# Key and query convolution of the output blocks, tap by tap on VectorE

### What does this kernel compute?

```python
D_MODEL = 1024; BATCH = 4; SEQ = 8192
DN_HEADS = 4; DN_HEAD_DIM = 128; CONV_K_QKV = 4

def causal_depthwise_conv(u, w):
    k = w.shape[0]
    s = u.shape[1]
    up = jnp.pad(u, ((0, 0), (k - 1, 0), (0, 0)))
    out = up[:, 0:s] * w[0]
    for j in range(1, k):
        out = out + up[:, j:j + s] * w[j]
    return out

    h = adaln(x, g_norm_mix[layer], shift_m, scale_m)
    p = h @ w_in[layer]
    gate_b, gate_c, h_conv, q, k, v, z, a, bt = jnp.split(p, split_at, axis=-1)
    ...
    qkv = jax.nn.silu(causal_depthwise_conv(jnp.concatenate([q, k, v], axis=-1), conv_w_qkv[layer]))
    q, k, v = jnp.split(qkv, [DN_QK, 2 * DN_QK], axis=-1)
    q = l2_normalize(heads(q))
    k = l2_normalize(heads(k))
    ...
    o = chunked_gated_delta_rule(q, k, v, g_dec, beta)
    ...
    x = x + gate_m[:, None, :] * y
    h = adaln(x, g_norm_ffn[layer], shift_f, scale_f)
    gt, up = jnp.split(h @ w_gate_up[layer], 2, axis=-1)
    x = x + gate_f[:, None, :] * ((jax.nn.silu(gt) * up) @ w_down[layer])
```

### Which lines change?

In the blocks with output the convolution of keys and queries leaves TensorE. VectorE multiplies the shifted row by the first tap weight of each channel into an f32 buffer, and adds the other three taps one after another, each waiting for the one before; the buffers are the two halves of `Ef`, which the decay steps also use. ScalarE then applies SiLU to that buffer. The blocks without output, and the values everywhere, are convolved as before. Some waits follow: for the halo columns, and for the free buffer.

```diff
--- before.py
+++ after.py
@@ -256,6 +256,7 @@
         pj_mm, pj_act, pj_dve, halo_pool = (ev(n) for n in ("pj_mm", "pj_act", "pj_dve", "halo_pool"))
         ab_mm, ck_mm, ck_act, ksq_dve, ss_mm, cv_mm, v_act, kt_mm, kt_act = (
             ev(n) for n in ("ab_mm", "ck_mm", "ck_act", "ksq_dve", "ss_mm", "cv_mm", "v_act", "kt_mm", "kt_act"))
+        ck_dve = ev("ck_dve")
         sca, scd, gc_mm, rows_mm, rows_dve = (ev(n) for n in ("sc_act", "sc_dve", "gc_mm", "rows_mm", "rows_dve"))
         em_mm, ef_act, g_mm, M_dve, er_mm, er_act, ea_mm, a_mm, attn_dve, qd_dve = (
             ev(n) for n in ("em_mm", "ef_act", "g_mm", "M_dve", "er_mm", "er_act", "ea_mm", "a_mm", "attn_dve", "qd_dve"))
@@ -553,6 +554,8 @@
                 mm.then_inc(*ab_mm.tick(b))
 
             def conv_k(b, t, h):
+                if full(b):
+                    return
                 bank = take("n", ("ck", b, t, h), ck_act.at(b, t, h))
                 if h == 0:
                     pe.wait_ge(*setup_pool.at("diag"))
@@ -569,6 +572,7 @@
             def conv_v(b, c):
                 bank = take("n", ("cv", b, c), v_act.at(b, c))
                 if c == 0:
+                    pe.wait_ge(*halo_pool.at(b, "in"))
                     pe.wait_ge(*pj_act.at(b, 2, 2))
                     pe.wait_ge(*pj_dve.at(b, 2, 3))
                 for h in range(4):
@@ -1043,7 +1047,9 @@
             def halo_in(b):
                 if b == 0:
                     return
-                pool.wait_ge(*(ck_mm.at(b - 1, 0, 3) if full(b - 1) else cv_mm.at(b - 1, 3)))
+                if full(b - 1):
+                    pool.wait_ge(*ck_dve.at(b - 1, 0, 3, 3))
+                pool.wait_ge(*cv_mm.at(b - 1, 3))
                 if b - 2 >= nblk_pre:
                     pool.wait_ge(*fd_mm.at(b - 2, 1, 2, 3))
                 c0 = 0 if full(b) else 4
@@ -1242,6 +1248,7 @@
             def conv_k(b, t, h):
                 src = (kT[set_of(b)] if t else qT)[:, h, :]
                 dst = (M[set_of(b)] if t else attn)[:, h, :]
+                conv_taps(b, t, h)
                 dve.wait_ge(*ck_act.at(b, t, h))
                 if t and h == 0 and b:
                     if full(b) and b > nblk_pre:
@@ -1251,6 +1258,28 @@
                 if t == 0 and h == 0 and b > nblk_pre:
                     dve.wait_ge(*o_mm.at(b - 1, 3))
                 dve.tensor_tensor(out=dst, in0=src, in1=src, op=ALU.mult).then_inc(*ksq_dve.tick(b, t, h))
+
+            def conv_taps(b, t, h):
+
+                if not full(b):
+                    return
+                cc, acc = t * 4 + h, Ef[:, h % 2, :]
+                if h == 0:
+                    dve.wait_ge(*halo_pool.at(b, "in"))
+                    dve.wait_ge(*pj_act.at(b, t, 2))
+                    dve.wait_ge(*pj_dve.at(b, t, 3))
+                if t == 1 and h < 2:
+                    if b > nblk_pre:
+                        dve.wait_ge(*attn_dve.at(b - 1, 3))
+                    dve.wait_ge(*lane_dve.at(b - 1, "out"))
+                else:
+                    dve.wait_ge(*(ck_act.at(b, t, h - 2) if h > 1 else ck_act.at(b, 1, h + 2)))
+                dve.tensor_scalar(out=acc, in0=qkvp[:, cc, 5:5 + TB], scalar1=cwq[:, cc, 0:1], scalar2=None, op0=ALU.mult
+                                  ).then_inc(*ck_dve.tick(b, t, h, 0))
+                for tap in range(1, 4):
+                    dve.wait_ge(*ck_dve.at(b, t, h, tap - 1))
+                    dve.scalar_tensor_tensor(out=acc, in0=qkvp[:, cc, 5 + tap:5 + tap + TB], scalar=cwq[:, cc, tap:tap + 1],
+                                             in1=acc, op0=ALU.mult, op1=ALU.add).then_inc(*ck_dve.tick(b, t, h, tap))
 
             def sumsq(b):
                 if full(b):
@@ -1591,8 +1620,9 @@
                                ).then_inc(*pj_act.tick(b, t, h))
 
             def conv_k(b, t, h):
-                act.wait_ge(*ck_mm.at(b, t, h))
-                act.activation(out=(kT[set_of(b)] if t else qT)[:, h, :], in_=psk(("ck", b, t, h))[:], func=AF.Silu
+                act.wait_ge(*(ck_dve.at(b, t, h, 3) if full(b) else ck_mm.at(b, t, h)))
+                act.activation(out=(kT[set_of(b)] if t else qT)[:, h, :], in_=Ef[:, h % 2, :] if full(b) else psk(("ck", b, t, h))[:],
+                               func=AF.Silu
                                ).then_inc(*ck_act.tick(b, t, h))
 
             def conv_v(b, c):
@@ -1634,7 +1664,9 @@
                     act.wait_ge(*M_dve.at(b, k_))
                 elif full(b) and b > nblk_pre:
                     act.wait_ge(*M_dve.at(b - 1, 3))
-                if b and c < (1 if full(b) else 2):
+                if full(b) and c == 0:
+                    act.wait_ge(*ck_act.at(b, 0, 3))
+                if b and not full(b) and c < 2:
                     act.wait_ge(*lane_dve.at(b - 1, "out"))
                 act.activation(out=Ef[:, i, :], in_=psk(("em", b, c))[:], func=AF.Exp).then_inc(*ef_act.tick(b, c, 0))
```

### What does the profiler show before the change?

The page is one execution under the profiler, slowest core; times in us unless marked ns, Lnnn a source line. Parts: engine busy times, 40 slices in busy tenths (PEclk is TensorE's granted clock), DMA queues, the critical chain, the costliest instruction groups (busy, mean ns, idle before and its releaser), DMA issues.

```text
span 2935.8 us, 49361 instructions; the slowest of 8 cores (2901.9 to 2935.8 us)
## 1 busy us (share of the span) xinstructions
PE 2418.5 (82%) x15863; PEld 1310.1 (45%) x16104; DVE 1300.9 (44%) x2595; ACT 870.7 (30%) x1501; POOL 565.4 (19%) x803
## 2 busy tenths in 40 slices
PE   4778767765785789988998998899899889989796
PEld 1444444434553444444444444444444444444343
DVE  1246666565656344334434433443443344344321
ACT  0322233322343332242233224223322422332220
POOL 3012443222212111120121112012111201211201
PEclk9889888877897899999999999999999999999898
DMA  7744467644332324434452543445244344524343
GB/s 183 171 117 128 105 152 195 154 115 115 122 91 65 101 86 150 142 120 135 122 172 75 157 140 125 136 125 171 89 146 142 119 136 132 163 83 132 135 128 108
DMA packets 361172, 380.30 MB, mean 130 GB/s; under 512 B 80944, under 2 KB 314672, under 8 KB 360928
## 3 DMA queue, kind: packets, MB, share of 16 engines
q1 hardware_dynamic: 350688, 355.78, 38.8%
q0 software_dynamic: 10240, 21.35, 5.3%
HBM read 364.35 MB, written 52.95 MB: 142 GB/s over the span
## 4 chain that ended last, share of the span: by engine, by line
PE 58%; DVE 13%; issue 10%; DMA 8%; ACT 4%; SPq 4%; POOL 2%; DVEq 1%; ACTq 0%; POOLq 0%
PE ps L524 25%; PE ps L794 9%; PE ps L530 3%; PE ps L768 2%; PE ps L503 2%; PE ps L565 2%; SPq L914 2%; PE ps L576 2%; DMA arena<-lane_dr 2%; DMA arena<-w_ada 1%; PE ps L654 1%; PE ps L672 1%; PE ps L513 1%; PE ps L651 1%; DMA arena<-b_bc 1%
## 5 line engine op out<-in xcount | busy, mean ns | idle before, releaser
L524 PE MATMUL ps<-arena,ring 128*128 128x512 bf16 x2739 | 641.6, 390 | 35.9 <-DVE arena L1216 27.2
L524 PE MATMUL ps<-h1T,ring 128*128 128x512 bf16 (+1 forms) x1821 | 412.8, 378 | 39.4 <-DMA ring<-win_bf 20.6
L524 PEld LDWEIGHTS ps<-arena,ring 128*128 128x128 bf16 x2816 | 277.1, 100 | 360.7 <-issue 70.7
L794 PE MATMUL ps<-ring,arena 128*128 128x512 bf16 x1370 | 307.7, 379 | 2.1
L524 PEld LDWEIGHTS ps<-h1T,ring 128*128 128x128 bf16 x1888 | 181.3, 100 | 237.7 <-issue 50.3
L1513 DVE TENSOR_TENSOR arena<-ps,arena 128x512 bf16<-128x512 f32 x176 | 121.5, 691 | 366.2 <-PE ps L524 334.2
L1714 ACT ACTIVATE arena<-ps 128x512 f32<-128x512 f32 x176 | 105.0, 596 | 402.2 <-PE ps L524 378.2
L794 PEld LDWEIGHTS ps<-ring,arena 128*128 128x128 bf16 x1408 | 135.3, 98 | 157.2 <-issue 0.2
L964 POOL TENSOR_TENSOR st<-st,prm 128x1 f32<-128x1 f32 (+2 forms) x192 | 158.3, 824 | 28.7 <-POOL st L1089 0.6
L1656 ACT ACTIVATE arena<-ps 128x512 bf16<-128x512 f32 x128 | 76.3, 596 | 268.3 <-PE ps L672 267.9
L768 PE MATMUL ps<-ring,arena 128*128 128x512 bf16 x502 | 122.8, 402 | 36.2 <-DVE arena L1507 31.9
(11 more groups left out here) (200 smaller groups left out, 3632.8 us busy)
## 6 DMA issues: line engine op xcount, KB each, us to landing
ring<-wgu_bf SPq DMA_DIRECT2D x80, 1024.0 KB, 6.2
ring<-win_bf SPq DMA_DIRECT2D x59, 1024.0 KB, 6.6
ring<-wdn_bf SPq DMA_DIRECT2D x32, 1024.0 KB, 6.7
xin<-x_own SPq DMA_DIRECT2D x48, 512.0 KB, 6.2
ring<-w_ada SPq DMA_DIRECT2D x10, 2048.0 KB, 9.6
xin<-x_pre SPq DMA_DIRECT2D x32, 512.0 KB, 5.2
ring<-wout_bf SPq DMA_DIRECT2D x16, 1024.0 KB, 5.7
out<-arena SPq DMA_DIRECT2D x32, 512.0 KB, 3.1
```

The costliest lines, as they stand in the source:

```text
L524: mm = pe.matmul(t[:, 0:n], lhsT=wt[:, kc, j * P:(j + 1) * P], rhs=hT[:, kc, c0:TB], start=(kc == 0), stop=(kc == 7))
L794: mm = pe.matmul(psk(("fd", b, hf, tt))[:], lhsT=actT[:, J, tt * P:(tt + 1) * P], rhs=rtile(("d", b, hf, G))[:, j, :], start=(J == 0), sto ...
```

### What were the times without the change?

| | |
|---|---|
| median of 3 runs | 2934.92 us (2932.85 to 3022.59) |
| time of the profiled execution | 2937.25 us |
| span of the profiled core | 2935.8 us (cores: 2901.9 to 2935.8) |
| TensorE matmul busy | 2418.5 us, 82% |
| VectorE busy | 1300.9 us, 44% |
| ScalarE busy | 870.7 us, 30% |
| GpSimd busy | 565.4 us, 19% |
| mean granted TensorE clock, all cores | 0.919 to 0.924 |

### What happened to the run time?

Slower: a run takes 4.5% more time than it did.

The kernel with the change takes 4.5% longer: ratio 1.045, 95% interval 1.042 to 1.048. Executions that compare with those of before took 3056.59 to 3066.98 us, against 2928.15 to 2934.92 us. The profiled execution took 3066.32 us, its slowest core 3065.0.

A forecast was written before the change was run, and what follows sets the result against it. TensorE bounds the output blocks before; with the change VectorE's chain, 37 to 39 us against 28, does. Eight blocks, each 10 to 13 us longer, add 80 to 105 us, plus some us for clock: 3035 us, range 3000 to 3075.

The forecast's parts named there:

- The size of a head: Output blocks, VectorE: four instructions, hand-overs, the wait for the SiLU and the square hold it 4.0 us a head, perhaps 4.3.
- The length of the chain: Output blocks, VectorE: eight heads at 32 to 34 us plus 5 us of normalizations and products, 37 to 39 us.
- The saved matmuls: Output blocks, TensorE: 32 matmuls fewer a block save 7.0 us, which turn into idle time at the sums of squares.
- VectorE's slack elsewhere: Feed-forward stage: VectorE's slack there can't give the lost time back, since the order is fixed; no size given.
- The start: Output blocks, first key convolution: VectorE's chain starts about 1 us late.
- The sum for eight blocks: All output blocks: each becomes 10 to 13 us longer, 80 to 105 us in eight.
- some us: TensorE after its idle time: it may be granted a lower clock; an allowance without a number.
- The other side: Output projection: VectorE starts convolutions there ahead of TensorE, the chain hides, about 2880 us; faster by over 2% 0.03.

### Why was the prediction right, and where its sum was short?

**The cause.** The change makes the kernel slower because VectorE takes 38.2 us a block for eight heads, one after another, where the kernel before had passed the same stretch in 28.2 us, and because TensorE, which does not pass a waiting step, stands in front of the sums of squares until the last square is there: 79.9 us in eight waits, seven of them of 10.3 to 11.8 us, and 43.1 us more in eight waits for ScalarE, whose SiLU of `z` stands in its program behind SiLUs of keys that wait for VectorE. Three further runs show it. With the square put behind the next head's taps, which only removes VectorE's wait for the SiLU, the chain fell to 32.2 us and the kernel from about 3066 to 3012 to 3016 us. With three of four taps left out the chain was 19.7 us and the kernel was faster than before the change, ratio 0.988 (0.983 to 0.994). With the matmuls put back on TensorE beside VectorE's taps the time stayed, 1.044 against 1.045.

**The size of a head: right.** The forecast was 4.0 to 4.3 us of VectorE for a head, of which 2.5 us for four instructions, 0.3 us for hand-overs, 0.8 us of waiting for the SiLU and 0.42 us for the square. Measured 4.22 us. A three-operand instruction took 751 ns, not the 660 ns read off one with 1024 columns; the first took 480 ns, as estimated; and the square and the following first tap overlap by 0.08 us, which was not in the sum.

**The length of the chain: right, with two errors that cancel.** 37 to 39 us were forecast and 38.2 measured. The forecast put three normalizations of 0.75 us and four products of 0.69 us inside the chain, 5 us. In the block read here only one normalization and two products (of the `c` and `h` projections) are, 1.9 us: two normalizations come ahead of the first tap, and the next product starts behind the last square. In their place stands an idle time of 2.08 us, which was not forecast: TensorE waits until ScalarE has emptied the PSUM bank of a `z` projection, ScalarE works off what has piled up behind its SiLU of a key, and VectorE then waits for ScalarE's copy of the `h` projection. This is that knot in the kernel after, in order of time:

```profile
2676.56 0.63 ACT L1624 ACTIVATE arena<-arena 128x512 bf16<-128x512 f32 x1 [4.25 <-DVE arena L1281]
2677.10 0.58 ACT L1732 ACTIVATE arena<-ps 128x512 bf16<-128x512 f32 x1
...
2677.82 3.57 PE L525 MATMUL ps<-h1T,ring 128*128 128x512 bf16 x8 [5.88 <-ACT arena L1732]
...
2679.01 0.62 ACT L1712 ACTIVATE arena<-ps 128x512 f32<-128x512 f32 x1
...
2679.80 0.69 DVE L1512 TENSOR_TENSOR arena<-ps,arena 128x512 bf16<-128x512 f32 x1 [2.08 <-ACT arena L1712]
```

VectorE delays ScalarE, ScalarE delays TensorE, and the delay comes back to VectorE through an engine that is busy for only 28% of the span.

**The saved matmuls: right.** It was said that the 7 us a block which TensorE saves turn into idle time. With the matmuls put back on TensorE the stretch from the first tap to the last sum of squares kept its length (38.3 us) and the kernel its time.

**VectorE's slack elsewhere gives nothing back: right.** From the last sum of squares of a block to the end of its part of the feed-forward stage nothing was recovered; the rest of a period grew by a mean of 1.7 us on the profiled cores, 2.5 us over all eight.

**The start: too small.** About 1 us of late start was forecast. The first tap came a mean of 20.3 us after the output projection began (17.4 to 22.4 in the seven blocks), the first convolution of TensorE before 17.8 us (16.1 to 20.2). In stretches where the clock stayed high it is 19.4 us against 17.2: VectorE must drain the output projection and do two normalizations first, 2.2 us. Over all eight cores the means are 20.0 and 17.9 us, so this is nearly all of it; the rest of the 2.5 us on the profiled cores goes with the clock, told below.

**The sum for eight blocks: the term that was short.** 10 to 13 us a block, 80 to 105 us in all, were forecast, with "some us" for a lower clock; the two profiled cores differ by 129 us. Seven blocks cost 12.8 us each, 90 us, at the upper end. The first output block cost 23.3 us, and it had been counted like the others. It has another neighbour: the chunk steps of the last block without output are woven into its convolutions, and their VectorE parts stand between the taps. TensorE's longest waits there, in the kernel after, are for such parts (L1452, L1470 and L1458; L1260 is the square):

```profile
PE ps L669 <- DVE arena L1452: 11.4, 2, 9.7
PE ps L595 <- DVE arena L1470: 3.7, 1, 3.7
PE ps L595 <- DVE arena L1260: 3.5, 1, 3.5
PE ps L658 <- DVE arena L1458: 3.2, 1, 3.2
```

VectorE was busy for 35.8 of 56 us in this stretch, 14.9 of 32 before. An average over like blocks hid the one block in which VectorE already had work. With it, 12 us in the rest of the periods, and 4 us at the two ends, the 129 us are accounted for. No run here changed the first block alone. But its time followed the length of VectorE's work: 55.0 us in the change, 45.4 with the square behind the next head's taps, 31.6 with one tap only, 31.7 before. That the woven chunk steps make it dearer than the others is read from the traces and not tested.

**The other side.** It was said that a chain hidden behind the output projection would give about 2880 us. VectorE did not start ahead of TensorE in any block. But the run with one tap shows that side to be real: once the chain is short enough, taking the matmuls away does make the kernel faster, by 0.6 to 1.7%. It brought about 2897 us and not 2880, since VectorE still started 2.6 us later than TensorE had, and the first output block gained nothing.

### What carries over to other kernels?

Work moved from a full engine to a half-empty one is paid in the stretch where it lands, and there as a chain: count start to start, with every wait between the engines that the order of the program puts into it, and compare it with what the full engine needs for the same stretch. When the receiving engine is the slower one there, the saving counts for nothing; first reorder so that it never waits for a third engine's answer inside the chain, which here was worth about 50 us of some 130. And look at the first of a row of like blocks by itself: its neighbours in a woven order may differ.

### What did the runs show of the hardware?

The granted TensorE clock fell as a consequence. Windows view of the kernel after, one block from the wait at `z` to just after the wait for the last square:

```profile
2672.00:2678.00 6.00, 0.18 (x1) 0.14 (x2) 4.17 (x7) 1.75 (x4) 0.00 (x0) 0.71 0.00 1
2678.00:2687.00 9.00, 8.96 (x48) 3.91 (x46) 5.68 (x10) 3.72 (x8) 0.00 (x0) 0.82 0.00 0
2687.00:2698.20 11.20, 0.04 (x2) 0.07 (x3) 8.10 (x14) 2.37 (x4) 0.00 (x0) 0.70 0.00 0
2698.20:2706.00 7.80, 6.97 (x51) 3.69 (x52) 1.84 (x6) 3.73 (x8) 0.19 (x1) 0.77 0.33 104
```

Each of these two idle stretches of TensorE holds a part at the lower of the two clock levels (means of 0.71 and 0.70), and the work behind it begins there (means of 0.82 and 0.77; the levels are 1.2 and 2.4 GHz). Between the waits this costs nothing here, since VectorE sets the end: with the matmuls put back on TensorE the same stretch ran at 0.94 and was as long (38.3 us). Behind the last wait the low clock goes on: in the seven later blocks the 28 us after the sums of squares ran at 0.77 to 0.82, against 0.88 before. With one tap only, where the wait is 0.5 us, they ran at 0.88 again; with the matmuls put back, where it is 6.8 to 9.1 us, at 0.78 to 0.81. Over the whole kernel the mean granted clock of a core was 0.894 to 0.900, against 0.919 to 0.924 before, and TensorE was busy for 2425.9 us against 2418.5, although 256 matmuls fewer were to be done. The Trainium skill, "TensorE: Matmul & The Clock Gate", section "What's actually happening", says that the idle state is the slow one and that activity lifts it; these rows agree.

The rows do not make it predictable from one wait. In the middle of each output projection TensorE waits 2.96 us for VectorE (3.25 in one place), in both kernels. Two such places, the first from the kernel before, the second from the kernel after:

```profile
2280.27 7.07 PE L768 MATMUL ps<-ring,arena 128*128 128x512 bf16 x32 [2.96 <-DVE arena L1507]
```

```profile
2648.00 10.01 PE L772 MATMUL ps<-ring,arena 128*128 128x512 bf16 x32 [2.96 <-DVE arena L1536]
```

The same wait was followed by a clock of 1.00 in one place and 0.70 in the other. This is not an effect of the change: of six such places in each kernel (the wait in the last projection is 14.1 us) the 32 matmuls behind the wait took 7.07 us in four before and in two after, and 8.5 to 10.0 us in the others. What decides it no run here shows; it moved this point by 0 to 3 us from block to block.

On VectorE an instruction that waits for the one before starts 0.10 us after its end (in the kernel after, the second tap at 2694.30, the first from 2693.71 for 0.48), while one that does not wait for it starts 0.08 us before that end (the first tap at 2693.71, the square from 2693.37 for 0.42). With the square moved behind the next head's taps, a square that did not have to wait started 0.08 us before the end of the last tap (2629.85, the taps from 2627.47 for 2.46), where the next tap of the same head starts 0.10 us after it. The Trainium skill, "VectorE: DVE Perf Modes", section "The DRAIN you can't avoid", tells of eight copies that took as long with a semaphore after each as with one after the last, and says that the semaphore costs nothing extra there. The pairs here are other instructions, and the wait on the one before goes with 0.18 us a pair, 0.5 us of each head's 4.22; no run here takes the wait alone away.
